# Wq K^T by halves of the heads, part of V Wo among the values, K and V parked in DRAM

### Which function is being tuned?

```python
D_MODEL, N_MEM, HEADS, HEAD_DIM = 2048, 256, 4, 512
h = rmsnorm(x, g_mix); proj = h @ w_in                     # 2048 x 3072
x = x + concat(pool(proj[:, :1024]), sgu(proj[:, 1024:])) @ w_out
h = rmsnorm(x, g_xattn); m = rmsnorm(mem, g_mem)
q = h @ w_q; k = m @ w_k; v = m @ w_v                      # 4 heads of 512
p = softmax(q k^T * 512**-0.5)                             # per head, 256 keys
x = x + (p v) @ w_o
h = rmsnorm(x, g_ffn)
x = x + (silu(h @ w_gate) * (h @ w_up)) @ w_down           # 5632 wide
return rmsnorm(x, g_final)
```

### What was edited?

The fq fold is formed by halves of the heads: a panel of `w_q` now holds eight 128-row groups of one half of the heads (0, 1 or 2, 3) by 512 columns, and its result is one contiguous 512 KB piece of one `wqk` panel, so fq steps 0 to 3 make the first half and 4 to 7 the second. The second half runs up to score 4, and each `wqk` panel waits only for the two folds that fill it. The second half of K is stored to DRAM and read back to `kback`, since its place is overwritten by the output projection. Fold staging moves: five folds through `room_st`, the rest through the ring `xst`, seen as two tiles. Folds are stored by one transfer each (fq had two). Panel steps per stage of pass 0 are now 17 among the input panels, 4 in the output projection, 7 in the scores and 4 among the values (before 20, 4, 8, 0).

```diff
-KV_AFTER = {("a", 0): 2, ("a", 1): 3, ("u", 0): 3, ("a", 2): 3, ("u", 1): 3, ("a", 3): 2, ("u", 2): 2, ("u", 3): 2,
-            ("wo", 0): 1, ("wo", 1): 1, ("wo", 2): 1, ("wo", 3): 1,
-            ("sc", 1): 1, ("sc", 3): 1, ("sc", 5): 1, ("sc", 6): 1, ("sc", 10): 1, ("sc", 11): 1, ("sc", 13): 1,
-            ("sc", 14): 1}
+KV_AFTER = {("a", 0): 2, ("a", 1): 2, ("u", 0): 2, ("a", 2): 2, ("u", 1): 2, ("a", 3): 3, ("u", 2): 3, ("u", 3): 1,
+            ("wo", 0): 1, ("wo", 1): 1, ("wo", 2): 1, ("wo", 4): 1, ("sc", 1): 1, ("sc", 2): 1, ("sc", 4): 1,
+            ("sc", 10): 1, ("sc", 11): 1, ("sc", 13): 1, ("sc", 14): 1, ("pv", 0): 2, ("pv", 1): 2}
...
-        xst = [sb(f"xst{i}", [128, T], F32) for i in range(4)]
+        xring = sb("xst", [128, 4, T], F32)
+        xst = [xring[:, i, :] for i in range(4)]
+        ring_st = [xring[:, 2 * i:2 * i + 2, :].rearrange("p c n -> p (c n)").bitcast(BF16) for i in range(2)]
...
+        def fold_place(st):
+            if st <= 20:
+                i = min(st - 16, 3)
+                return room_st[i], room_stored[i]
+            return ring_st[(st - 21) % 2], ring_stored[(st - 21) % 2]
+
+        def fold_free(eng, st):
+            if st in (16, 17):
+                eng.wait_ge(*summed.at("vv", 15))
+            elif st in (18, 19):
+                eng.wait_ge(*vt_stored.at())
+            elif st == 20:
+                eng.wait_ge(*room_stored[3].at(19))
+            elif st in (21, 22):
+                eng.wait_ge(*dve_out.at("wo", 0, 1, KC - 1))
+            else:
+                eng.wait_ge(*fold_place(st)[1].at(st - 2))
...
             def store_fold(st):
                 kind, i = kv_kind(st)
+                place, stored = fold_place(st)
...
-                    kh, kk = divmod(2 * i, 8)
-                    for hf in range(2):
-                        sp.dma_start(out=wqk_d[hf, kh, :, kk:kk + 2, :], in_=fqst[i % 4][:, hf, :, :]
-                                     ).then_inc(*fq_stored[i % 4].tick(i, hf))
+                    hf, q = divmod(i, 4)
+                    dst = wqk_d[hf, q // 2, :, 4 * (q % 2):4 * (q % 2) + 4, :]
                 else:
-                    sp.dma_start(out=vwo_d[i, :, :, :], in_=fvst[i % 2]).then_inc(*fv_stored[i % 2].tick(i))
+                    dst = vwo_d[i, :, :, :]
+                sp.dma_start(out=dst.rearrange("p k n -> p (k n)"), in_=place).then_inc(*stored.tick(st))
...
+            sp.wait_ge(*act_out.at("k", 14))
+            sp.wait_ge(*dve_out.at("k", 15))
+            sp.dma_start(out=kT_d[:, :, :], in_=kT[:, KC // 2:KC, :]).then_inc(*kt_stored.tick())
...
             sp.wait_ge(*summed.at("wo", 0, 1, KC - 1))
+            sp.wait_ge(*kt_stored.at())
+            sp.dma_start(out=kback, in_=kT_d[:, :, :]).then_inc(*kt_back.tick())
             sp.dma_start(out=vback, in_=vT_d[:, :, :]).then_inc(*vt_back.tick())
-            for n in range(16):
-                for st in kv_after(0, "sc", n):
-                    store_fold(st)
+            for st in range(21, 32):
+                store_fold(st)
+            for b in range(2):
+                sp.wait_ge(*ring_stored[b].at(30 + (b + 1) % 2))
             for n in range(32, 96):
                 stage(n)
...
-                if what == ("wqk", 0, 0):
-                    for b in range(4):
-                        gp.wait_ge(*fq_stored[b].at(4 + b, 1))
+                if what[0] == "wqk":
+                    for st in range(16 + 4 * what[1] + 2 * what[2], 18 + 4 * what[1] + 2 * what[2]):
+                        gp.wait_ge(*fold_place(st)[1].at(st))
                 if what[0] == "vwo":
-                    for b in range(2):
-                        gp.wait_ge(*fv_stored[b].at(2 * what[1] + b))
+                    for st in range(24 + 2 * what[1], 26 + 2 * what[1]):
+                        gp.wait_ge(*fold_place(st)[1].at(st))
...
-                        for cc in range(2):
-                            for hf in range(2):
-                                b = bank("fq", 2 * i + cc, hf)
-                                for hh in range(2):
-                                    for dc in range(4):
-                                        d = 4 * (2 * hf + hh) + dc
-                                        m = pe.matmul(ps[:, b, hh * 256:(hh + 1) * 256],
-                                                      lhsT=w[:, d, cc * 128:(cc + 1) * 128], rhs=kT[:, d, :],
-                                                      start=(dc == 0), stop=(dc == 3))
-                                m.then_inc(*summed.tick("fq", 2 * i + cc, hf))
+                        if i == 5:
+                            pe.wait_ge(*kt_back.at())
+                        keys = kT[:, 8 * hf:8 * hf + 8, :] if i < 5 else kback
+                        for cc in range(4):
+                            b = bank("fq", i, cc)
+                            for hh in range(2):
+                                for dc in range(4):
+                                    m = pe.matmul(ps[:, b, hh * 256:(hh + 1) * 256],
+                                                  lhsT=w[:, 4 * hh + dc, cc * 128:(cc + 1) * 128],
+                                                  rhs=keys[:, 4 * hh + dc, :], start=(dc == 0), stop=(dc == 3))
+                            m.then_inc(*summed.tick("fq", i, cc))
...
```

More of the change, by code:

```diff
@@ L95, in panel_plan @@
             kv(p, "sc", n)
-        out += [("vwo", i) for i in range(4)]
+        for i in range(4):
+            out.append(("vwo", i))
+            kv(p, "pv", i)
         for gi, (f0, nf) in enumerate(FF_GROUPS):
@@ L165, in _program @@
     W = dict(wa=din("w_a", [4, 128, KC, PW]), wu=din("w_u", [4, 128, KC, PW]), wout=din("w_out", [8, 128, KC, PW]),
-             k=din("w_k", [8, 128, KC, PW]), vv=din("w_val", [8, 128, KC, PW]), fq=din("w_qT", [8, 128, KC, PW]),
+             k=din("w_k", [8, 128, KC, PW]), vv=din("w_val", [8, 128, KC, PW]), fq=din("w_qT", [8, 128, 8, 512]),
              fv=din("w_o", [8, 128, KC, PW]), gate=din("w_gate", [22, 128, KC, PW]), up=din("w_up", [22, 128, KC, PW]))
@@ L178, in _program @@
     vT_d = nc.dram_tensor("vt_s", [128, KC, NMEM], BF16).ap()
+    kT_d = nc.dram_tensor("kt_s", [128, KC // 2, NMEM], BF16).ap()
     PANELS = panel_plan()
@@ L242, in _program @@
         vT = room[1][:, 12 * T:16 * T].bitcast(BF16).rearrange("p (c m) -> p c m", c=KC)
-        fqst = [r[:, c * T:(c + 2) * T].bitcast(BF16).rearrange("p (h c n) -> p h c n", h=2, c=2)
-                for r, c in ((room[0], 8), (room[0], 10), (room[1], 12), (room[1], 14))]
+        room_st = [r[:, c * T:(c + 2) * T].bitcast(BF16) for r, c in
+                   ((room[0], 8), (room[0], 10), (room[1], 12), (room[1], 14))]
         ymt = [ym[:, t * KC:(t + 1) * KC, :] for t in range(2)]
@@ L250, in _program @@
         vback = ym[:, 24:32, :].rearrange("p c (two m) -> p (c two) m", two=2)
-        fvst = [ym[:, 16 + 4 * i:20 + 4 * i, :].rearrange("p c (two n) -> p (c two) n", two=2) for i in range(2)]
+        kback = ym[:, 16:20, :].rearrange("p c (two m) -> p (c two) m", two=2)
         hid = [ym[:, t * KC:(t + 1) * KC, :] for t in range(2)]
@@ L265, in _program @@
         mem_land = [signal(f"mem_land{i}", 16) for i in range(2)]
-        fq_stored = [signal(f"fq_stored{i}", 16) for i in range(4)]
-        fv_stored = [signal(f"fv_stored{i}", 16) for i in range(2)]
+        room_stored = [signal(f"room_stored{i}", 16) for i in range(4)]
+        ring_stored = [signal(f"ring_stored{i}", 16) for i in range(2)]
         vt_stored = signal("vt_stored", 16)
         vt_back = signal("vt_back", 16)
+        kt_stored = signal("kt_stored", 16)
+        kt_back = signal("kt_back", 16)
         y_stored = [[signal(f"y_stored{t}_{i}", 16) for i in range(8)] for t in range(2)]
@@ L316, in stage @@
                     sp.wait_ge(*stage_used(n - 4))
-                sp.dma_start(out=xst[n % 4][:], in_=x[2 * p + t, :, c, :]).then_inc(*xst_land[n % 4].tick(n))
+                sp.dma_start(out=xst[n % 4], in_=x[2 * p + t, :, c, :]).then_inc(*xst_land[n % 4].tick(n))
             def store_fold(st):
                 kind, i = kv_kind(st)
+                place, stored = fold_place(st)
                 sp.wait_ge(*act_out.at("fold", st))
@@ L474, in kv @@
                     elif kind == "fq":
+                        hf, q = divmod(i, 4)
+                        w = wsl[SLOT[j]][:, :].rearrange("p (d n) -> p d n", d=8)
                         if i == 0:
@@ L769, in kv @@
                         copy_out(vT[:, 2 * i, :], psum("vv", 2 * i)[:, 0:NMEM], "vv", 2 * i)
[L770 to L775, removed]
                     else:
                         fold_free(act, st)
-                        for h in (0, 2):
-                            copy_out(fvst[i % 2][:, 2 * h:2 * h + 2, :],
-                                     psum("fv", i, h).rearrange("p (a n) -> p a n", a=2), "fv", i, h)
+                        place = fold_place(st)[0].rearrange("p (c n) -> p c n", c=4)
```

(24 more changed lines are left out.)

### What does the profiler show before the change?

One profiled execution on the slowest core, in us unless ns is written; L12 is line 12 of the kernel. 1 busy time (PEld: TensorE's weight loads), 2 busy tenths in 40 slices (PEclk: granted clock), 3 DMA queues, 4 the chain that ended last, 5 costly groups with the idle time before them and its releaser, 6 DMA issues.

```text
span 2842.1 us, 36501 instructions; the slowest of 8 cores (2826.1 to 2842.1 us)
## 1 busy us (share of the span) xinstructions
PE 2771.3 (98%) x13596; PEld 1314.5 (46%) x13596; DVE 1033.0 (36%) x1653; ACT 545.2 (19%) x1036; POOL 132.4 (5%) x250
## 2 busy tenths in 40 slices
PE   6999899999999999999999999999999999999996
PEld 2566445444444444444444444444444444444443
DVE  4645143532322333123244653362221222212236
ACT  4301244620000111000143023460000000000012
POOL 2000000000000000000000000000000000000000
PEclk9999999999999999999999999999999999999998
DMA  9899966643444555443479446144444434444343
GB/s 233 134 152 185 193 165 167 151 78 65 89 74 82 109 114 118 72 81 63 82 164 228 69 92 154 58 90 75 74 80 79 79 66 83 75 77 81 65 78 130
DMA packets 64732, 305.91 MB, mean 108 GB/s; under 512 B 7344, under 2 KB 8496, under 8 KB 38448
## 3 DMA queue, kind: packets, MB, share of 16 engines
q0 software_dynamic: 37344, 242.53, 46.9%
q1 hardware_dynamic: 27216, 61.04, 6.7%
HBM read 492.06 MB, written 26.21 MB: 182 GB/s over the span
## 4 chain that ended last, share of the span: by engine, by line
PE 94%; DMA 4%; DVE 1%; issue 0%; ACT 0%; POOL 0%; DVEq 0%; ACTq 0%; POOLq 0%; SPq 0%
PE ps L517 57%; PE ps L706 21%; PE ps L671 4%; PE ps L648 4%; PE ps L538 4%; DMA xst<-x 2%; PE ps L471 1%; DMA wsl<-w_v 1%; PE ps L496 1%; DMA wsl<-w_a 1%; DVE xT L966 1%; PE ps L484 1%; PE ps L508 0%; PE ps L447 0%; PE ps L634 0%
## 5 line engine op out<-in xcount | busy, mean ns | idle before, releaser
L517 PE MATMUL ps<-hT,wsl 128*128 128x512 bf16 x6656 | 1442.0, 380 | 0.0
L517 PEld LDWEIGHTS ps<-hT,wsl 128*128 128x128 bf16 x6656 | 650.5, 98 | 785.2 <-issue 3.9
L706 PE MATMUL ps<-ym,wsl 128*128 128x512 bf16 x2816 | 609.3, 380 | 0.0
L706 PEld LDWEIGHTS ps<-ym,wsl 128*128 128x128 bf16 x2816 | 275.4, 98 | 332.8 <-issue 1.1
L906 ACT ACTIVATE sgt<-sgt 128x512 f32<-128x512 f32 x176 | 110.6, 630 | 1379.8 <-DVE sgt L1200 1379.8
L1225 DVE TENSOR_TENSOR xT<-ps,xT 128x512 f32<-128x512 f32 x192 | 132.8, 692 | 440.4 <-PE ps L706 440.4
L1200 DVE TENSOR_TENSOR sgt<-ps,rstd 128x512 f32<-128x512 f32 x176 | 121.8, 692 | 469.6 <-PE ps L517 463.7
L1211 DVE TENSOR_TENSOR ym<-ps,sgt 128x512 bf16<-128x512 f32 x176 | 121.7, 692 | 339.3 <-PE ps L517 339.3
L517 PE MATMUL ps<-ym,wsl 128*128 128x512 bf16 x1024 | 224.8, 383 | 12.3 <-DVE xT L1138 12.3
L958 DVE TENSOR_TENSOR sqacc<-sqacc,sq 128x512 f32<-128x512 f32 (+1 forms) x255 | 170.4, 669 | 10.3 <-ACT sq L740 5.2
L517 PEld LDWEIGHTS ps<-ym,wsl 128*128 128x128 bf16 x1024 | 100.5, 98 | 134.8 <-issue 16.8
(11 more groups left out here) (109 smaller groups left out, 1041.6 us busy)
## 6 DMA issues: line engine op xcount, KB each, us to landing
wsl<-w_gate POOLq DMA_DIRECT2D x44, 1024.0 KB, 8.4
wsl<-w_up POOLq DMA_DIRECT2D x44, 1024.0 KB, 8.1
xst<-x SPq DMA_DIRECT2D x128, 256.0 KB, 5.4
wsl<-w_down POOLq DMA_DIRECT2D x32, 1024.0 KB, 9.3
wsl<-w_out POOLq DMA_DIRECT2D x16, 1024.0 KB, 11.0
y<-xT SPq DMA_DIRECT2D x32, 512.0 KB, 7.1
wsl<-w_down POOLq DMA_DIRECT2D x16, 768.0 KB, 6.5
xT<-x POOLq DMA_DIRECT2D x16, 512.0 KB, 34.8
```

The source lines that it names most:

```text
L517: m = pe.matmul(ps[:, b, :], lhsT=w[:, k, cc * 128:(cc + 1) * 128], rhs=src[:, k, :], start=(k == 0), stop=(k == KC - 1))
L706: m = pe.matmul(ps[:, b, :], lhsT=w[:, k * PW + cc * 128:k * PW + (cc + 1) * 128], rhs=hid[t][:, k, :], start=(k == 0), stop=(k == nf - 1))
```

### What were the times without the change?

| | |
|---|---|
| time, median of 3 | 2846.63 us (2844.29 to 3111.02) |
| time of the profiled execution | 2843.62 us |
| its span, slowest core | 2842.1 us (cores 2826.1 to 2842.1 us) |
| granted TensorE clock, mean | 0.993 to 0.995 by core |
| TensorE busy | 2771.3 us (98%) |
| VectorE, ScalarE busy | 1033.0 us (36%), 545.2 us (19%) |
| chain that ended last | TensorE 94%, DMA 4%, VectorE 1% |

### What was predicted before the run?

The prediction took TensorE to bound the kernel; 3 us off for `w_a`, 7 for the residual wait and 2 for the clock, against a new 3 to 4 us wait, came near -9 us: 2838 us, between 2825 and 2852.

### What happened to the run time?

New time over old: 0.9956, so close to no change.

| | before | after |
|---|---|---|
| time, median of 7 runs | 2849.83 us | 2838.11 us |
| ratio of the times | | 0.9956 (95% interval 0.9944 to 0.9968) |
| time of the profiled execution | 2843.62 us | 2829.85 us |
| its span, slowest core | 2842.1 us | 2828.3 us |
| the other cores | 2826.1 to 2838.2 us | 2819.4 to 2827.3 us |

The ratio means 12.5 us, 0.44% of the time: a small gain, clear of the noise. Some runs of every kernel, here and in the experiments, hold cores with a lower clock for a part or all of the time; the ratios leave the longest of them out, so kernels are compared by ratios and waits and not by medians.

The account below looks back on a forecast made before the run.

Parts of the forecast that it names:

- TensorE bounds the kernel, and only its idle time and its clock can move: Whole kernel: TensorE busy 2771.3 of 2842.1 us; idle time and lower clock before the values stage give at most about 27 us.
- Moving three panels out of the input stage relieves the transfers: Input stage: three of twenty panels leave, 10.5 us of TensorE work moves later, transfers are relieved by about a tenth.
- The residual wait falls by 7 us of 12.3, since chunks will still land late: Output projection: 7 us less TensorE waiting for residual chunks; loads still late, with a panel after most early steps.
- 3 us off for `w_a`: Input stage: TensorE's wait for the `w_a` weight panels, put down to saturated transfers, shrinks by 3 us.
- A new chain of store and load before score 8 costs 3 to 4 us: Scores: fold after score 4 is stored and reloaded before mid score 8; wait 3 to 4 us, where 2.1 is lost.
- 2 us for the clock: Input stage and output projection: 2 us less lost below full clock, of deficits of some 1.7 and 5.4 us.
- The way to the slower side, late stores in front of the second half of the scores: Scores: store lands after 19.4 us, second half waits 14 us, residual stall stays, about 2858 us; slower had chance 0.02.

### Why was the prediction right?

The prediction was 2838 us, about 9 us down; measured were 2838.11 us and a ratio of 0.9956, which is 12.5 us down. That the medians agree within 0.2 us is luck: the gain was larger than forecast, and the median of the kernel before came out at 2849.83 us where the forecast started from 2846.63 us. The main cause: halves of the heads allow three of the eight query-key folds to be made during the scores, so that 21 panel steps instead of 24 run in the stretch up to the end of the output projection, where the transfers are full (DMA share 0.94 to 1.02). With that TensorE's wait for residual chunks of x fell from 4.1 to 12.3 us by core, mean 6.8, to zero, and the clock that had fallen to 0.93 there on the slowest core stayed at 1.00. Beside this the wait at score 8 for the panel that is read back (2.3 us on the mean) went. In all, the mean core lost 7.5 us less to waits and an estimated 2.5 us less to the clock.

What the runs say for it, waits for residual chunks, mean of eight cores:

| kernel | steps ahead of the scores | wait, us |
|---|---|---|
| before | 20 + 4 | 6.8 |
| before, first stores from another queue | 20 + 4 | 14.8 |
| before, three weight loads cut to 1/16 | 20 + 4 | 5.6 |
| before, one store per fold | 20 + 4 | 6.7 |
| before, fourth inner step later | 20 + 4 | 8.2 |
| before, three fold steps left out | 17 + 4 | 0.9 |
| changed, two stores per fold | 17 + 4 | 0.9 |
| changed, inner steps in a row | 17 + 4 | 0 |
| changed, old input schedule | 20 + 1 | 0 |
| changed, old input schedule and two stores per fold | 20 + 1 | 0, but 2.8 for a fold's eviction |
| changed | 17 + 4 | 0 |

Each row is one execution. The four kernels with 24 steps and one queue for stores and chunks lie between 5.6 and 8.2 us, too close to rank them by one execution each; no kernel with 21 steps waits above 0.9 us for the chunks.

Point by point:

- **TensorE bounds the kernel, and only its idle time and its clock can move: right.** It is busy for 2771.3 us before and 2769.5 us after. On the slowest cores the waits fell from 53.9 to 41.4 us, and the spans by 13.8 us.
- **Moving three panels out of the input stage relieves the transfers: right in the relief, wrong in the place.** With the 20 steps of before put back among the input panels, and three of the four taken out of the output projection instead, the gain was whole (ratio 0.9948, no wait for residual chunks). The three steps only have to leave the stretch as a whole.
- **The residual wait falls by 7 us of 12.3, since chunks will still land late: mis-sized.** All 12.3 us went on that core. The chunks do land late: VectorE waits 26.9 us for them, where it was 44.0. As I read it, it no longer outlasts TensorE's lead over VectorE, which the program sets at eight PSUM banks; this is argued, not shown by a run. I forecast from the transfers alone and did not count the lead.
- **3 us off for `w_a`: wrong.** That wait went on the slowest core, and one for `w_u` came, 4.5 us there; over the cores the two are 1.5 us before and 2.1 us after. The panels a3 and u2 now have three steps behind each, where they had two. With the old input schedule such waits stayed too (1.3 to 4.2 us on seven cores, none on one), so nothing was gained here either way.
- **A new chain of store and load before score 8 costs 3 to 4 us: it is there and costs nothing.** I had 16 us for it against 13 us of cover. After, the last fold ends on TensorE at 433.8 us, its store is issued at 434.7 us, the `wqk` load at 437.87 us, and it is needed from the middle of score 8, at about 446.6 us. The store had at most 3.2 us where I took 8.0, and loads of `wqk_s` have a median of 5.6 us where I took 7.0. The old wait of 1.9 to 2.7 us went as well: the slot for that panel comes free after the step at score 4, where it was the one after score 6. In the sum I had counted the new wait in full and not taken the old one off.
- **2 us for the clock: about right, from a sum that was too large.** The prediction found 0.07 x 77 = 5.4 us in the output projection and 1.7 us in the input stage. But of the 10.3 us at the lower clock in the output projection TensorE was busy for 5.37 us only; the rest lay in its wait. So the stretch cost about 2.7 us, the two together 4.4 us, and 3.0 us are lost after, behind the wait for `w_u`. That leaves 1.4 us on the slowest cores and 2.5 us on the mean of all.
- **The way to the slower side, late stores in front of the second half of the scores: it did not come**, since the transfers are not full there (DMA share 0.70).

Against the sum of the prediction the slowest core gained 5.3 us more on the residual chunks and 5.6 us more at score 8 (2.1 us saved, 3.5 us forecast as a loss), and 4.1 us less on `w_a` and `w_u`, with 0.6 us less from the clock. The errors cancel only in part: the terms of the forecast add up to 8.5 us, and the spans of the slowest cores differ by 13.8 us.

Of the other parts one store per fold adds nothing measurable, and the rest were not tried alone. One store per fold, in the kernel before, left the wait at 3.7 to 8.1 us; two stores per fold in the changed kernel gave 0.9956, the ratio of the change itself. Which part of a step matters, its load, its stores or the four PSUM banks it takes from TensorE's lead, is not settled: with three loads cut the mean wait was 5.6 us, with the packets of the stores halved 6.7 us, neither clear of the 6.8 us of before, and the banks were not tried by themselves. Nor was the gain from the `wqk_s` wait, 2.3 us on average, isolated in a run; it is read from the traces.

### What carries over to other kernels?

Where an engine is busy for 98% of the time, look for the stretch in which transfers are full and take whole steps out of it, to wherever the DMA share is lower; how they are spread inside the stretch mattered little here. Count the lead that buffers give before charging a late transfer to the bound engine: 26.9 us of VectorE's waiting cost TensorE nothing. A stretch at a lower clock costs only as far as the engine works in it: of 10.3 us, 4.9 us were idle anyway. And look at every core: the wait that went was 12.3 us on the slowest and 4.1 us on the fastest.

### What did the hardware show that I had not expected?

Queues that compete share more nearly by packets than by bytes. With the first fold stores moved to ScalarE's queue, three queues of core 2 got 519 packets (weights), 460 (chunks) and 502 (stores) in 30 us, but 3.83, 0.85 and 0.91 MB. The Trainium skill, "DMA: Bandwidth & Descriptors", section "Queues, rings and completion order", says that each DMA engine goes round the queue rows that have work, packet by packet. The trace agrees roughly: these counts are near each other, but on three other cores the queue of the chunks got up to 685 and that of the stores down to 423. Moving stores to a second queue did not free the chunks: with one queue for both TensorE waited 6.8 us for them on average, and with two 14.8 us. Why it is so much more, and not just the same, the runs don't show.
